# A hybrid layer with expert retrieval: softmax scaling moved to VectorE, ten more gathered rows before the routing, gates read back sixteen blocks at a time

### Which function is being tuned?

```python
# sublayer 1, attention part
m = jnp.maximum(jnp.max(s, axis=-1, keepdims=True), sink)
p = jnp.exp(s - m)
w = p / (jnp.sum(p, axis=-1, keepdims=True) + jnp.exp(sink - m))
o = jnp.einsum('bchgqk,bckhd->bcqhgd', w.astype(vb.dtype), vb)
...
x = layer_norm(ALPHA * x + mixed @ w_out[l], ln1_g[l], ln1_b[l])
# sublayer 2
v1, i1 = lax.top_k(s1, PEER_TOPK)
v2, i2 = lax.top_k(s2, PEER_TOPK)
cand = (v1[..., :, None] + v2[..., None, :]).reshape(PEER_BLOCK, PEER_HEADS, PEER_TOPK * PEER_TOPK)
sc, ci = lax.top_k(cand, PEER_TOPK)
e = (jnp.take_along_axis(i1, ci // PEER_TOPK, axis=-1) * PEER_NKEYS
     + jnp.take_along_axis(i2, ci % PEER_TOPK, axis=-1))
g = jax.nn.softmax(sc, axis=-1)
hid = jnp.einsum('thkd,td->thk', u[e], xt)
act = jax.nn.gelu(hid.astype(f32), approximate=False)
out = jnp.einsum('thk,thkd->td', (g * act).astype(v.dtype), v[e])
```

### What was edited?

In the softmax of the front, VectorE multiplies the exponentials by the reciprocal sums with one instruction for each half of the chunks; before, ScalarE did it with one instruction for each chunk and pair of heads, in its order before the last token projections. Ten more gathered rows are taken before the routing of tile 1 (EARLY_ROWS), and there are more by the end of the one-hots (HOT_ROWS, MID_ROWS). Inside the front, the rows before the causal mask and the states are fewer, and there are three instead of two after each state. The gates' exponential, the turning of the picks and the spreading begin three blocks earlier. The gates are read back sixteen blocks at a time instead of eight, the first slice at block 124 instead of 114, and the buffers of the gates and of the value columns lie elsewhere, with seven instead of eight of the latter.

```diff
-UBUFS, VBUFS = 4, 8
+UBUFS, VBUFS = 4, 7
-GBLK = 8
+GBLK = 16
 EXP1_AT = 24
-EXP_AT = 49
-TURN_AT = 51
-SPREAD_AT, SPREAD_END = 52, 120
-GATES_AT, VALUES_AT = 114, 118
+EXP_AT = 46
+TURN_AT = 48
+SPREAD_AT, SPREAD_END = 49, 120
+GATES_AT, VALUES_AT = 124, 118
-EARLY_ROWS, PAIR_ROWS, HALF_ROWS = 192, 6, 7
-HOT_ROWS = 126
-MID_ROWS = 374
+EARLY_ROWS, PAIR_ROWS, HALF_ROWS = 202, 6, 7
+HOT_ROWS = 130
+MID_ROWS = 386
-AT_CUM, AT_SOFT, AT_HGRN, AT_SOFT2, AT_CAUSAL, AT_STATE, AT_REC, AT_MIX, PAIR_STEP = 44, 50, 52, 56, 64, 68, 76, 90, 16
-ODD_STEP, AT_OUT, OUT_STEP, HGRN_STEP, STATE_STEP = 5, 148, 2, 3, 2
+AT_CUM, AT_SOFT, AT_HGRN, AT_SOFT2, AT_CAUSAL, AT_STATE, AT_REC, AT_MIX, PAIR_STEP = 44, 50, 52, 56, 57, 60, 76, 90, 16
+ODD_STEP, AT_OUT, OUT_STEP, HGRN_STEP, STATE_STEP = 5, 148, 2, 3, 3
...
-    return min(4 * NE, MID_ROWS + int(3.2 * min(i, EXPERTS - FIRST)) + int(1.1 * max(0, i - EXPERTS + FIRST)))
+    return min(4 * NE, MID_ROWS + int(3.2 * min(i, EXPERTS - FIRST)) + int(1.05 * max(0, i - EXPERTS + FIRST)))
...
-        v_buf = [view(kb, D) for kb in (172, 176, 164, 168, 48, 52, 56, 60)]
+        v_buf = [view(kb, D) for kb in (140, 144, 176, 48, 52, 56, 60)]
-        g_buf = [view(kb, STORED, GBLK, GROUP) for kb in (140, 104)]
+        g_buf = [view(kb, STORED, GBLK, GROUP) for kb in (164, 104)]
...
+                if c == VALUES_AT:
+                    sp.wait_ge(pick_ready, len(DENSE))
+                    for i in range(3):
+                        load_v(i)
                 if c == GATES_AT:
-                    sp.wait_ge(pick_ready, len(DENSE))
                     for k in range(2):
                         sp.wait_ge(g_stored[k], 16 * (STORED // 2))
+                    sp.wait_ge(g_done, QUADS)
                     load_gates(0)
-                if c == VALUES_AT:
-                    for i in range(2):
-                        load_v(i)
-            sp.wait_ge(g_done, QUADS)
-            for i in range(2, 4):
-                load_v(i)
-            for i in range(4, VBUFS):
+            for i in range(3, VBUFS):
                 sp.wait_ge(h_done, EXPERTS + i + 1 - VBUFS)
                 load_v(i)
...
-                for c in range(F.nc):
-                    act.wait_ge(F.soft_den, c // (F.nc // 2) + 1)
-                    for j in range(PAIRS):
-                        last = fn(F.SC[:, c, j, :], F.SC[:, c, j, :], ACT.Copy, scale=F.den[:, c, j:j + 1])
-                    last.then_inc(F.soft_done, 1)
                 for k in range(TOK_EARLY + 1, N_TOK):
                     copy_tok(k)
...
-                    v.reciprocal(F.den[:, cs, :], F.den[:, cs, :]).then_inc(F.soft_den, 1)
+                    steps(lambda: v.reciprocal(F.den[:, cs, :], F.den[:, cs, :]))
+                    v.tensor_tensor(F.SC[:, cs, :, :], F.SC[:, cs, :, :],
+                                    F.den[:, cs, :].unsqueeze(3).to_broadcast([P, nch // 2, PAIRS, P]),
+                                    ALU.mult).then_inc(F.soft_done, nch // 2)
```

More of the change, by code:

```diff
@@ L145, in __init__ @@
         self.soft_exp = sem(f"{name}_soft_exp")
-        self.soft_den = sem(f"{name}_soft_den")
         self.soft_done = sem(f"{name}_soft_done")
```

### What did one profiled run look like?

One profiled execution on the slowest core, in us unless ns is written; L12 is line 12 of the kernel. 1 busy time (PEld: TensorE's weight loads), 2 busy tenths in 40 slices (PEclk: granted clock), 3 DMA queues, 4 the chain that ended last, 5 costly groups with the idle time before them and its releaser, 6 DMA issues.

```text
span 1576.5 us, 17999 instructions
## 1 busy us (share of the span) xinstructions
PE 1523.9 (97%) x6542; PEld 1086.3 (69%) x6542; DVE 1115.7 (71%) x2434; ACT 274.9 (17%) x543; POOL 615.2 (39%) x516
## 2 busy tenths in 40 slices
PE   8899998889999999999999999999999999999998
PEld 7798787665558566888889999898744444444443
DVE  1413899977769999999869889899374636355472
ACT  2611113720010112111133333333000000000000
POOL 0000646457655542222225545567342433334210
PEclk9999997879999999999999999999999999999999
DMA  9586988778999896888879999999999999999972
GB/s 337 175 289 218 355 317 302 253 239 306 412 399 395 303 412 224 305 289 309 299 258 415 415 414 414 414 413 406 402 374 386 373 387 387 395 375 381 406 269 87
DMA packets 142856, 532.39 MB, mean 338 GB/s; under 512 B 15024, under 2 KB 30128, under 8 KB 130480
## 3 DMA queue, kind: packets, MB, share of 16 engines
q0 software_dynamic: 73728, 268.47, 45.2%
q1 hardware_dynamic: 68176, 250.19, 42.2%
q10 hardware_dynamic: 864, 12.58, 1.9%
HBM read 503.92 MB, written 27.26 MB: 337 GB/s over the span
## 4 chain that ended last, share of the span: by engine, by line
PE 84%; DMA 7%; DVE 5%; ACT 2%; issue 1%; POOL 0%; SPq 0%; DVEq 0%
PE bank L899 28%; PE bank L875 22%; PE bank L855 7%; PE bank L763 7%; DMA arena<-u_d,arena 5%; PE bank L605 4%; PE bank L579 3%; PE bank L893 2%; PE bank L775 2%; PE bank L777 2%; DVE arena L1210 2%; PE bank L796 1%; DMA arena<-u_cols_d 1%; PE bank L843 1%; DMA arena<-w_items_d 1%
## 5 line engine op out<-in xcount | busy, mean ns | idle before, releaser
L1655 POOL DMA_INDIRECT arena<-u_d,arena x256 | 339.3, 1326 | 410.8 <-DVE arena L1592 165.1
L1655 POOL DMA_INDIRECT arena<-v_d,arena x256 | 275.7, 1077 | 477.9 <-DVE arena L1229 392.1
L875 PE MATMUL bank<-arena 128*128 128x256 f32 x2048 | 454.8, 380 | 3.7 <-DMA arena<-u_cols_d 3.7
L899 PE MATMUL bank<-arena 128*128 128x512 f32 x1024 | 439.6, 592 | 0.0
L875 PEld LDWEIGHTS bank<-arena 128*128 128x128 f32 x2048 | 385.2, 191 | 54.0 <-issue 2.2
L899 PEld LDWEIGHTS bank<-arena 128*128 128x128 f32 x1024 | 194.6, 190 | 244.5 <-issue 242.5
L1210 DVE CUSTOM_DVE_ANT_0 arena<-arena 128x1024 f32<-128x1024 f32 x256 | 303.3, 1220 | 33.2 <-DMA arena<-u_d,arena 32.7
L1229 DVE SCALAR_TENSOR_TENSOR arena<-arena 128x1024 f32<-128x1024 f32 x254 | 320.3, 1281 | 2.1 <-DMA arena<-v_d,arena 1.7
L1557 DVE TENSOR_TENSOR arena<-arena 128x192 f32<-128x192 f32 x128 | 44.8, 350 | 202.0 <-DMA arena<-act_d 161.6
L855 PE MATMUL bank<-arena 128*128 128x128 f32 (+1 forms) x512 | 115.4, 385 | 1.4 <-ACT arena L1068 1.4
L763 PE MATMUL bank<-arena 128*128 128x128 f32 (+1 forms) x512 | 113.4, 383 | 0.0
(11 more groups left out here) (203 smaller groups left out, 1100.9 us busy)
## 6 DMA issues: line engine op xcount, KB each, us to landing
arena<-w_items_d SPq DMA_DIRECT2D x66, 1024.0 KB, 6.5
arena<-u_cols_d SPq DMA_DIRECT2D x128, 512.0 KB, 7.0
arena<-v_cols_d SPq DMA_DIRECT2D x128, 512.0 KB, 8.2
act_d<-arena SPq DMA_DIRECT2D x12, 1024.0 KB, 10.3
gates_d<-arena ACTq DMA_DIRECT2D x6, 2048.0 KB, 12.1
arena<-gates_d SPq DMA_DIRECT2D x16, 768.0 KB, 14.2
arena<-act_d SPq DMA_DIRECT2D x12, 1024.0 KB, 15.9
arena<-u_d,arena POOLq DMA_INDIRECT x256, 13.3
```

The lines of the kernel that those rows point to most:

```text
L875: last = mm(bank[:, 4 + c % 2, 0:ND], u_buf[:, c % UBUFS, k, :], B.act_in[:, k, B.n - ND:B.n], start=k == 0, stop=k == KC - 1)
L899: return mm(bank[:, 2 * n + half, :], act_slot(i)[:, n * P:(n + 1) * P], v_buf[i % VBUFS][:, half * 512:(half + 1) * 512], start=i == 0, s ...
L1655: pool.indirect_dma_start(rows[:, r % SLOTS, :], None, table, bass.IndirectOffsetOnAxis(eidx[:, t, k:k + 1], 0)).then_inc(landed[r % SLOTS ...
```

### How long did it take before?

| | |
|---|---|
| median of 3 runs | 1582.64 us (1573.82 to 1583.54) |
| the profiled execution | 1578.35 us, span 1576.5 us |
| granted TensorE clock, mean | 0.981 |
| TensorE matmul busy | 1523.9 us (97%) |
| VectorE busy | 1115.7 us (71%) |
| ScalarE busy | 274.9 us (17%) |
| GpSimd busy | 615.2 us (39%) |
| memory traffic | 532.39 MB, mean 338 GB/s |

### Did it help?

Change in run time: +1.1%.

| | before | changed |
|---|---|---|
| median of 10 runs | 1576.95 us (1572.35 to 1585.24) | 1595.85 us (1591.35 to 1600.66) |
| span of the profiled execution | 1576.5 us | 1591.8 us |
| granted TensorE clock, mean | 0.981 | 0.977 |

The changed kernel is slower: ratio 1.0113, 95% interval 1.0089 to 1.0137, about 18 us by the ratio. The two profiled spans differ by 15.3 us.

What follows compares the result with a forecast made beforehand. TensorE, busy 97% of the span, was taken as the bound, so only its short gaps (52.6 us) could change. Terms -7.5 + 5.5 + 2 + 0.5 gave about nothing: 1582 us expected, between 1573 and 1590.

Steps and rivals of the forecast that it cites:

- The saving in the softmax: Front-stage softmax: scaling moved from ScalarE to VectorE saves 7 us in tiles 1 to 3 and 0.5 us in tile 0.
- The stall at the exponential: Gates' exponential: VectorE comes 11 us too late, ScalarE stands still for it, and TensorE loses 5 to 6 us.
- The other half of the lateness: Gates' exponential: asked for three blocks of 3.45 us earlier (10.4 us), with both engines starting the stretch about 7 us earlier.
- the old slack of 11.4 us: Gates' exponential, kernel before: VectorE delivers its argument, then waits 11.38 us for ScalarE.
- the forecast's own sum: Gates' exponential: VectorE 11 us late, with 1.3 us table load and 6.9 us running ahead, costs TensorE 5 to 6 us.
- the table load: Gates' exponential: a load of 1.3 us counted into TensorE's loss.
- running ahead: Gates' exponential: TensorE can run two blocks (6.9 us) ahead through its two banks.
- The clock: After TensorE's idle stretch at the exponential: granted clock 0.50 some ten us later, which may cost another 2 us.
- The reading back of the gates: Gates read 24 us before the first weighted block; smaller reads landed within 15 us, so nothing to 1 us.
- the combine: The combine keeps TensorE full and stays as it is.

### Why was the prediction wrong?

The forecast was 1582 us, 1573 to 1590 us, with no change beyond 1%. It started from the 1582.64 us of three runs. Measured were 1595.85 us against 1576.95 us before (ten runs each), ratio 1.0113. The main cause is that the ten gathered rows put before the routing of tile 1 make VectorE late with the argument of the gates' exponential, which ScalarE now reaches earlier. The exponential stands in ScalarE's order between the GELUs of the hidden blocks, and the picks that TensorE has to turn (transpose) at block 48 need it too; TensorE stands still for 16.8 us. Taking back those ten rows and nothing else brought the ratio from 1.0113 to 1.0029; with the gates' reads as before, taking them back brought it from 1.0104 to 0.9977, 19 us between medians on one chip.

**The saving in the softmax, forecast 7.5 us: right.** The hidden stage began 8.6 us earlier in the trace, and the kernel before with the softmax part alone (the multiply on VectorE and the fewer rows of the front) was 6.3 us faster (ratio 0.9960, 0.9938 to 0.9983).

**The stall at the exponential, forecast 5 to 6 us: this is the step that failed; it was 16.8 us.** The forecast saw VectorE's lateness and mis-sized it: it had ScalarE wait 11 us, and measured were 20.8 us. It took the ten rows at 1.2 us each, VectorE's own time for one, and let VectorE keep the 7 us gained in the softmax. In truth VectorE delivered the argument at 795.1 us instead of 783.7 us, 11.4 us later, where the sum had it 5 us later. The kernel before, timeline of VectorE from the end of the last normalisation to the start of the routing (MAX8):

```profile
522.67 32.11 DVE L1229 SCALAR_TENSOR_TENSOR arena<-arena 128x1024 f32<-128x1024 f32 x26
556.11 2.48 DVE L1229 SCALAR_TENSOR_TENSOR arena<-arena 128x1024 f32<-128x1024 f32 x2 [1.33 <-DMA arena<-v_d,arena]
559.00 5.04 DVE L1229 SCALAR_TENSOR_TENSOR arena<-arena 128x1024 f32<-128x1024 f32 x4 [0.41 <-DMA arena<-v_d,arena]
563.96 0.87 DVE L1433 MAX8 arena<-arena 128x8 f32<-128x128 f32 x4
```

and the changed kernel:

```profile
514.63 32.14 DVE L1221 SCALAR_TENSOR_TENSOR arena<-arena 128x1024 f32<-128x1024 f32 x26
548.87 7.60 DVE L1221 SCALAR_TENSOR_TENSOR arena<-arena 128x1024 f32<-128x1024 f32 x6 [2.10 <-DMA arena<-v_d,arena]
559.05 2.48 DVE L1221 SCALAR_TENSOR_TENSOR arena<-arena 128x1024 f32<-128x1024 f32 x2 [2.58 <-DMA arena<-v_d,arena]
562.41 5.03 DVE L1221 SCALAR_TENSOR_TENSOR arena<-arena 128x1024 f32<-128x1024 f32 x4 [0.87 <-DMA arena<-v_d,arena]
569.08 2.48 DVE L1221 SCALAR_TENSOR_TENSOR arena<-arena 128x1024 f32<-128x1024 f32 x2 [1.64 <-DMA arena<-v_d,arena]
572.58 2.48 DVE L1221 SCALAR_TENSOR_TENSOR arena<-arena 128x1024 f32<-128x1024 f32 x2 [1.03 <-DMA arena<-v_d,arena]
574.98 0.87 DVE L1428 MAX8 arena<-arena 128x8 f32<-128x128 f32 x4
```

VectorE did begin 8.0 us earlier. But once it has used up the rows that lay ready, it goes at the pace at which they land: the last 16 rows took 26.1 us, 1.63 us each, and the ten rows more cost 19.1 us (60.35 us for 42 rows against 41.29 us for 32), not 12 us: some 12.4 us of VectorE's own time and 6.5 us more of waits. In the changed kernel with only these ten rows taken back, the 32 rows took 41.5 us. The trace of before held the hint: VectorE already waited twice for rows there, 1.33 and 0.41 us.

**The other half of the lateness.** ScalarE came to the exponential 20.7 us earlier: 10.4 us for the three blocks, 8.6 us for the softmax, and 1.7 us left over; the forecast had 17.4 us. Together with VectorE's 11.4 us that eats the old slack of 11.4 us and leaves ScalarE waiting 20.8 us. With that wait in place of 11 us, the forecast's own sum (1.3 us for the table load more, 6.9 us of running ahead less) gives 15.2 us. The 1.6 us left are small things: TensorE ran ahead 6.5 us, and it then waited for the picks, for which VectorE still had to normalise the gates after the exponential. With the exponential back at its old place, that wait was 6.4 us and the gap before the picks 2.35 us, but the time fell only from a ratio of 1.0113 to 1.0079, since VectorE was as late for the one-hots that follow (5.9 us of waits instead of 1.1 us).

**The clock, forecast 2 us: right in size for this stall, and partly by luck.** TensorE stood still for 16.8 us; the granted clock was 0.50, the 1.2 GHz level, between 790 and 795 us, inside that gap, 0.53 between 795 and 800 us, and 1.00 (2.4 GHz) from 800 us on. The work from the picks to the first spread took 1.9 us longer, a short wait included. The forecast had priced it for a stall a third as long, and it did not have the 3.1 us of low clock at the end of the stage. The Trainium skill, "TensorE: Matmul & The Clock Gate", Part 1, says that a clock gate sets TensorE's clock by how busy it has been recently, 1.2 GHz when idle and 2.4 GHz when busy; the windows of this case agree, 0.50 at the end of the gap and 1.00 in full work.

**The reading back of the gates, forecast nothing to 1 us: wrong in the trace, and its size in time is only partly settled.** The forecast asked whether the gates would land before they were needed. They did, after 16.9 us, some 14 us before the combine. (The forecast took the smaller reads of before as landing within 15 us; the first of them had taken 16.9 us too.) What came late was the block of u that SyncE asks for 3 us behind the gates: TensorE waited 4.8 us for it, and the last three blocks took 3.1 us longer at the low clock. The landing times of the u loads between 1100 and 1135 us in the changed kernel:

```profile
DMA to landing us min/median/max: 6.7/9.6/15.1
```

The longest is the block behind the gates. It is no slower than before: in the kernel before, the block of u behind its first read of the gates, asked for at 1064.55 us, took 15.6 us. What differs is the place. Among the spreads a block comes every 4.35 us, and TensorE was ready for that block 13.9 us after it was asked for, so it waited 1.7 us. Behind the spreads a block comes every 3.45 us, and it was ready after 10.3 us, so it waited 4.8 us. The Trainium skill, "DMA: Bandwidth & Descriptors", section "Queues, rings and completion order", says that the DMAs of one issuing queue share a ring on each DMA engine, whose descriptors are taken in order; the 15.1 and 15.6 us behind the gates, against 6.7 us for the block just ahead of them in either kernel, agree with that. It is hardly the size of the slice: with slices of eight at the same place the wait was still 3.9 us. In time, with the ten rows taken back, putting the reads wholly as before brought the ratio from 1.0029 to 0.9977, about 8 us, with intervals apart; with the ten rows in, it went only from 1.0113 to 1.0104, within the intervals. Why the reads cost less beside the stall stays open. The traces point to the late place, but place and buffers were not tried one by one.

**Nothing came from the combine**: it took 446.9 us from its first matmul to the end of the span in both kernels.

### What carries over to other kernels?

Price work that is moved ahead of a deadline by the pace of what feeds it, not by the engine's own time for one piece: a few short waits for a transfer in the old profile can mean, as here, that the next pieces come at the transfer's rate. Add up what both sides of a meeting point move: here the engine that delivers went 11 us later and the one that takes 21 us earlier, against a slack of 11 us. And when a large read is moved late, look at what the same queue is asked for right behind it, and how soon that is needed at the new place: the same landing time of some 15 us cost 1.7 us at one place and 4.8 us at the other.

### What did the runs show of the hardware that was not expected?

A gathered row is 128x1024 float32, 524,288 bytes. While the projection weights also come in, one item of 1024 KB for each 11.66 us of TensorE's work (552.27 to 563.93 us), the DMA engines are fully busy. Window of the changed kernel: length, busy times, clock, DMA share, GB/s.

```profile
560.00:570.00 10.00, 10.00 (x40) 6.48 (x39) 7.42 (x7) 2.08 (x5) 6.32 (x6) 1.00 1.02 413
```

Less the 90 GB/s of the weights (1,048,576 bytes in 11.66 us) there remain some 323 GB/s, which by this estimate is 1.62 us for a row. Measured were 1.63 us from VectorE's first wait to the routing, and 1.69 us from the first to the last wait. So here a row is priced by the bandwidth that the weights leave. The kernel before had the same rate in this stretch, and the price could have been worked out from its trace:

```profile
550.00:560.00 10.00, 10.00 (x39) 6.29 (x38) 8.26 (x7) 1.31 (x3) 7.31 (x8) 1.00 1.02 413
```

The bytes of a read say little about its landing time under such load: at the same place of the hidden stage, with the DMA engines as busy (share 1.03), the gates of eight blocks (768 KB) landed in 15.4 us and those of sixteen (1,536 KB) in 16.9 us.
